# Row moves by small transfers, direct stack writes and a reordered attention in a two-block transformer kernel

## What was changed

Projections: the permutation matmuls go; ScalarE instead issues small transfers (2, 8 or 4 for each tile) that copy the partner rows of `T` into another buffer of `T`, from which VectorE multiplies. Index stage: the stacking matmuls, their copies and the meeting of the engines go; ScalarE writes the rounded rows straight into the stack's partitions, and VectorE the low parts, while the projections run. Four memory blocks run ahead of the first index product. Attention: ScalarE's exponentials come one turn later and VectorE's normalisation two turns after the logits, behind the masks, and the query split comes last in a turn. End of the stick-breaking attention: the low parts of its output are made three steps earlier, by GpSimd and VectorE in turn, and seven of the eight blocks of the second output tile run between the last steps.

```diff
+def swaps(t):
+    step, half, rows = (HD, HD // 8, P) if t >= T_K else (IDX_D, IDX_D // 8, IDX_D if t == T_KI else P)
+    return [(r + a * half, r + (1 - a) * half, half) for r in range(0, rows, step) for a in range(2)]
...
-EARLY_AT = {PAIR_STEPS * (SB_H // 2 - 1) + 10 + 2 * j: j for j in range(EARLY)}
+EARLY_AT = {PAIR_STEPS * (SB_H // 2 - 1) + 7 + 2 * j: j for j in range(EARLY)}
+FIRST_AT = {n + 9: j for n, j in EARLY_AT.items()}
...
 # GpSimd, stick steps
+                    if n in EARLY_AT and EARLY_AT[n] % 2 == 0:
+                        j, k = EARLY_AT[n], Y2_ORDER[EARLY_AT[n]]
+                        pool.wait_ge(parts["y2"][0], j + 1)
+                        pool.tensor_tensor(a_lo[:, k, :], y2_f[:, k, :], a_hi[:, k, :].bitcast(F32), ALU.subtract
+                                           ).then_inc(y2_low, 1)
...
 # TensorE, projections
-                    turn(0, T[:, 0, :], [(0, mats["rep_ki"]), (1, mats["rep_swap_ki"])])
...
-                if t >= 2:
-                    turn(t - 1, T[:, (t - 1) % 2, :], [(t + 1, mats["swap_idx" if t - 1 < T_K else "swap_att"])])
...
-            for n in range(IDX_H + 1):
...
-                    pe.matmul(side[0:STACK, n % 2, c:e], stack_mats[r, m, :], hi[r, c:e], start=True, stop=False)
-                    last = pe.matmul(side[0:STACK, n % 2, c:e], stack_mats[r, m + 1, :], lo[r, c:e], start=False, stop=True)
-                last.then_inc(stacked, 1)
-            pe.wait_ge(stack_copied, IDX_H + 1)
...
+            for b in range(BEFORE_INDEX):
+                memory_block(T_MEM, b)
+            emptied(pe, T_V)
+            for b in range(TB):
+                last = pe.transpose(side[:, 1, b * P:b * P + P], T[:, T_V % 2, b * P:b * P + P], ident[:, :])
+            last.then_inc(att_v_turned, 1)
+            pe.wait_ge(idx_split, 1 + IDX_H)
...
 # TensorE, stick steps
+                if n in FIRST_AT:
+                    j = FIRST_AT[n]
...
+                    product((T_OUT2 + 1) % 2, halves(dense, (U_OUT2 + 1) % 2), a_hi, a_lo, j + 1, begin=j, end=False, order=Y2_ORDER)
...
 # ScalarE
+            def swap_rows(t):
+                act.drain()
+                for to, at_row, rows in swaps(t):
+                    act.dma_start(T[to:to + rows, 3 - t % 2, :], T[at_row:at_row + rows, t % 2, :]).then_inc(swapped[t % 2], 16)
...
-                for n in LOGITS_AT.get(x, ()):
+                for n in LOGITS_AT.get(x - 1, ()):
                     exponentials(n)
...
 # VectorE
-                dve.tensor_tensor(T[:, 2 + t % 2, :], side[:, v % 2, :], rope_tab[:, tab + 1, :], ALU.mult
-                                  ).then_inc(turn_free[v % 2], 1)
+                dve.wait_ge(swapped[c], 16 * sum(len(swaps(u)) for u in range(c, t + 1, 2)))
+                dve.tensor_tensor(T[r, other, :], T[r, other, :], rope_tab[r, tab + 1, :], ALU.mult)
...
+                for n in LOGITS_AT.get(x, ()):
+                    mask(n)
+                for n in LOGITS_AT.get(x - 2, ()):
+                    normalise(n)
                 if x in QUERIES_AT:
                     split_queries(QUERIES_AT[x])
-                for n in LOGITS_AT.get(x, ()):
-                    mask(n)
-                for n in LOGITS_AT.get(x - 1, ()):
-                    normalise(n)
```

More of the change, by code:

```diff
@@ L114 @@
 STACK = 3 * IDX_D
-MATRICES = ("ident", "ones", "swap_att", "swap_idx", "rep_ki", "rep_swap_ki", "causal_q", "strict_q")
+MATRICES = {"ident": 104, "ones": 104.5, "causal_q": 107, "strict_q": 107.5}
+BEFORE_INDEX = 4
+def swaps(t):
+    step, half, rows = (HD, HD // 8, P) if t >= T_K else (IDX_D, IDX_D // 8, IDX_D if t == T_KI else P)
+    return [(r + a * half, r + (1 - a) * half, half) for r in range(0, rows, step) for a in range(2)]
 HEAD_STEPS = 12
@@ L223, in build @@
         T = at("T", [P, 4, S], F32, 88)
-        mats = {name: at(name, [P, P], F32, 104 + 0.5 * n) for n, name in enumerate(MATRICES)}
+        mats = {name: at(name, [P, P], F32, kib) for name, kib in MATRICES.items()}
         ident, ones = mats["ident"], mats["ones"]
@@ L251, in build @@
         m_in = at("m_in", [P, KB, MEM], F32, Y0 + 98)
[L253 to L257, removed]
+        ki_stack = at("ki_stack", [P, S], F32R, Y0 + 106)
         qi_stack = at("qi_stack", [P, IDX_H, IDX_S], F32R, Y0 + 50)
@@ L325, in build @@
         yc_ready = sem("conv_out_ready")
-        turned, roped, turn_free = sem("proj_turned"), sem("proj_rotated"), pair("turn_free")
-        idx_round, idx_split, stacked, stack_copied = (sem("index_rounded"), sem("index_split"), sem("index_stacked"),
-                                                       sem("index_stack_copied"))
+        y2_low = sem("y2_split_by_pool")
+        swapped, roped, wi_turned, att_v_turned, att_v_taken = (pair("proj_rows_swapped"), sem("proj_rotated"),
+                                                                sem("index_weights_turned"), sem("att_values_turned"),
+                                                                sem("att_values_taken"))
+        idx_round, idx_split = sem("index_rounded"), sem("index_split")
         idx_ready, rel_ready, rel_used = sem("index_products"), sem("relu_ready"), sem("relu_used")
@@ L436, in _ @@
             sp.dma_start(small[:, :], io["small"]).then_inc(consts_in, 16)
-            for name in MATRICES[:2]:
+            for name in tuple(MATRICES)[:2]:
                 sp.dma_start(mats[name][:, :], io[name]).then_inc(consts_in, 16)
@@ L444, in _ @@
             sp.dma_start(m_in[:, :, :], io["mem_t"]).then_inc(mem_loaded, 16)
-            for name in MATRICES[2:]:
+            for name in tuple(MATRICES)[2:]:
                 sp.dma_start(mats[name][:, :], io[name]).then_inc(tables_in, 16)
             sp.dma_start(rope_tab[:, :, :], io["rope_tab"]).then_inc(tables_in, 16)
-            sp.dma_start(stack_in[:, :], io["stack_mats"]).then_inc(tables_in, 16)
             with sp.Fori(1, TILES // RAW) as i:
@@ L458, in _ @@
                 sp.dma_start(raw[:, r, :], io["w_stream"][t]).then_inc(weights_loaded[r], 16)
-        CONSTS, TABLES = 16 * 3, 16 * len(MATRICES)
+        CONSTS, TABLES = 16 * 3, 16 * 3
         @block.gpsimd
@@ L686, in _ @@
             spread(0, 0)
[L689 to L698, removed]
             for t in range(T_KI, T_MEM):
@@ L702, in _ @@
                     first_two(t, t, parts["h"][1], lambda: first_sums(1), lambda: spread(0, 1), 4, 7, 0)
-                    pe.wait_ge(tables_in, TABLES)
                     memory_squares()
@@ L714, in _ @@
                     pe.wait_ge(mem_scaled, KB)
-                    turn(0, T[:, 0, :], [(0, mats["rep_ki"]), (1, mats["rep_swap_ki"])])
-                    pe.wait_ge(turn_free[0], 1)
+                    emptied(pe, T_KI)
                     for b in range(TB):
@@ L721, in _ @@
                                          skip_group_check=True)
-                    last.then_inc(turned, 1)
-                if t >= 2:
-                    turn(t - 1, T[:, (t - 1) % 2, :], [(t + 1, mats["swap_idx" if t - 1 < T_K else "swap_att"])])
[L725 to L730, removed]
-            for n in range(IDX_H + 1):
[L734 to L743, removed]
-                    pe.matmul(side[0:STACK, n % 2, c:e], stack_mats[r, m, :], hi[r, c:e], start=True, stop=False)
-                    last = pe.matmul(side[0:STACK, n % 2, c:e], stack_mats[r, m + 1, :], lo[r, c:e], start=False, stop=True)
-                last.then_inc(stacked, 1)
-            pe.wait_ge(stack_copied, IDX_H + 1)
+                    last.then_inc(wi_turned, 1)
             def memory_block(t, b):
@@ L766, in _ @@
                     pe.wait_ge(rel_ready, n - 1)
+                if n == 1:
+                    pe.wait_ge(att_v_taken, 1)
                 for c in range(0, P * (i + 1), 512):
@@ L770, in _ @@
                 last.then_inc(idx_ready, 1)
-                memory_block(T_MEM + n // KB, n % KB)
+                m = n + BEFORE_INDEX
+                if m < IDX_STEPS:
+                    memory_block(T_MEM + m // KB, m % KB)
             pe.wait_ge(rel_ready, IDX_STEPS)
@@ L1050, in _ @@
                     turn_values(*TURN_V[n])
-            pe.wait_ge(v_split, SB_H)
-            pe.wait_ge(y_copied, 2 * SB_H)
[L1054 to L1058, removed]
+                if n in FIRST_AT:
+                    j = FIRST_AT[n]
+                    if j == 0:
+                        pe.wait_ge(v_split, SB_H)
+                        pe.wait_ge(weights_split, T_OUT2 + 2)
+                    pe.wait_ge(parts["y2"][1] if j % 2 else y2_low, j // 2 + 1)
+                    product((T_OUT2 + 1) % 2, halves(dense, (U_OUT2 + 1) % 2), a_hi, a_lo, j + 1, begin=j, end=False, order=Y2_ORDER)
+            pe.wait_ge(y_copied, 2 * SB_H)
+            product(T_OUT2 % 2, halves(dense, U_OUT2 % 2), a_hi, a_lo, EARLY, end=False, order=Y2_ORDER)
+            pe.wait_ge(parts["y2"][1], KB // 2)
+            for n in range(2):
```

(79 more changed lines are left out.)

## The computation

```python
# first block: projections, rotation of q, k, qi, ki, then the index scores and the attention
proj = rms_norm(x, g_mix[l]) @ w_in[l]
q, k, v, qi, ki, wi, conv_in, qc, gate_pre = split_cols(proj, PROJ_SIZES)
q = partial_rope(q.reshape(b, s, N_ATT_HEADS, HEAD_DIM), cos_a, sin_a)     # x1*c - x2*s, x2*c + x1*s
k = partial_rope(...); qi = partial_rope(...); ki = partial_rope(...)
...
rel = jax.nn.relu(jnp.einsum('bqhd,bsd->bqhs', qi_b, ki).astype(jnp.float32))
score = jnp.einsum('bqh,bqhs->bqs', wi_b.astype(jnp.float32), rel) * idx_scale
_, sel = lax.top_k(score, topk)                                             # 256 of up to 1024 keys
logits = ...; p = jax.nn.softmax(logits, axis=-1); o = jnp.einsum('bqgrk,bqkgd->bqgrd', p, v_sel)
...
# second block: stick-breaking attention, then the output projection
mix = merge_heads(stick_breaking_attention(q, k, v))
y = jnp.concatenate([mix, mem_out.astype(mix.dtype)], axis=-1) @ w_out[layer]
```

## Baseline

| | |
|---|---|
| median of 3 runs | 3115.48 us (3112.72 to 3116.6) |
| profiled execution | 3111.55 us, span 3109.8 us |
| TensorE matmul busy | 2907.6 us (93%) |
| VectorE busy | 1689.6 us (54%) |
| ScalarE busy | 789.0 us (25%) |
| GpSimd busy | 1160.1 us (37%) |
| share of the ending chain | TensorE 80%, VectorE 12%, ScalarE 3% |

### Its profile

How to read it: one execution, slowest core, us unless ns; L and a number is a source line. 1 busy time by engine, 2 the same in 40 slices (tenths; PEclk the granted TensorE clock), 3 DMA queues, 4 the chain that set the end, 5 groups by cost and what they waited for, 6 DMA issues and landing times.

```text
span 3109.8 us, 34850 instructions
## 1 busy us (share of the span) xinstructions
PE 2907.6 (93%) x13074; PEld 2347.0 (75%) x13074; DVE 1689.6 (54%) x2299; ACT 789.0 (25%) x1441; POOL 1160.1 (37%) x649
## 2 busy tenths in 40 slices
PE   7987999998899999999999889999798999999997
PEld 5675878886577788888888668878585888888885
DVE  3475899987554423233232638888846233333327
ACT  4055011114622201011020456666613000000003
POOL 2330334442033334333333416555432344433331
PEclk9978999998999999999999999999898999999998
DMA  3110122221051111111111110000020111111111
GB/s 146 41 34 7 48 68 77 79 81 61 1 190 41 41 48 48 47 48 53 47 47 48 62 74 28 21 28 26 16 95 28 48 48 47 47 47 53 48 47 61
DMA packets 45051, 165.37 MB, mean 53 GB/s; under 512 B 4880, under 2 KB 6160, under 8 KB 43920
## 3 DMA queue, kind: packets, MB, share of 16 engines
q1 hardware_dynamic: 37168, 129.31, 12.5%
q10 hardware_dynamic: 7776, 34.61, 2.9%
HBM read 147.12 MB, written 16.78 MB: 53 GB/s over the span
## 4 chain that ended last, share of the span: by engine, by line
PE 80%; DVE 12%; ACT 3%; issue 3%; DVEq 1%; DMA 0%; POOL 0%; ACTq 0%; SPq 0%; POOLq 0%
PE dense L558 21%; PE dense L559 21%; PE dense L562 21%; DVE stay L2060 2%; DVE a_lo L1638 2%; PE dense L978 2%; PE dense L979 2%; PE dense L980 2%; PE dense L598 1%; PE dense L599 1%; PE dense L600 1%; PE side L1016 1%; ACT T L1198 1%; PE side L1005 1%; DVE T L1617 1%
## 5 line engine op out<-in xcount | busy, mean ns | idle before, releaser
L467 POOL TENSOR_TENSOR w_hi<-raw,zero 128x1024 fp32r<-128x1024 f32 x210 | 400.8, 1909 | 1565.6 <-PE dense L562 1298.7
L558 PE MATMUL dense<-a_hi,w_hi 128*128 128x512 f32 x2000 | 783.6, 392 | 14.1 <-DVE T L1791 5.6
L559 PE MATMUL dense<-a_lo,w_hi 128*128 128x512 f32 x2000 | 780.3, 390 | 0.0
L562 PE MATMUL dense<-a_hi,w_lo 128*128 128x512 f32 x2000 | 617.5, 390 | 0.0
L469 POOL TENSOR_TENSOR w_lo<-raw,w_hi 128x1024 fp32r<-128x1024 f32 x210 | 526.1, 2505 | 16.5
L558 PEld LDWEIGHTS dense<-a_hi,w_hi 128*128 128x128 f32 x2000 | 377.0, 188 | 95.8 <-issue 7.7
L559 PEld LDWEIGHTS dense<-a_lo,w_hi 128*128 128x128 f32 x2000 | 376.8, 188 | 79.2 <-issue 1.2
L562 PEld LDWEIGHTS dense<-a_hi,w_lo 128*128 128x128 f32 x2000 | 376.6, 188 | 78.5
L558 PE MATMUL dense<-b_hi,w_hi 128*128 128x512 f32 x832 | 327.2, 393 | 5.2 <-DVE T L1966 2.5
L559 PE MATMUL dense<-b_lo,w_hi 128*128 128x512 f32 x832 | 324.7, 390 | 0.0
L1946 DVE TENSOR_TENSOR x_res<-x_res,dense 128x1024 f32<-128x1024 f32 x100 | 122.0, 1220 | 329.6 <-PE dense L562 328.3
(11 more groups left out here) (277 smaller groups left out, 4360.0 us busy)
## 6 DMA issues: line engine op xcount, KB each, us to landing
raw<-in_w_stream SPq DMA_DIRECT2D x231, 512.0 KB, 3.3
x_in<-in_x_t SPq DMA_DIRECT2D x8, 512.0 KB, 7.4
spill_gate<-T ACTq DMA_DIRECT2D x8, 512.0 KB, 2.6
spill_part<-gates ACTq DMA_DIRECT2D x8, 512.0 KB, 2.6
back<-spill_gate ACTq DMA_DIRECT2D x8, 512.0 KB, 3.7
back<-spill_part ACTq DMA_DIRECT2D x8, 512.0 KB, 4.6
x_res<-in_x_t ACTq DMA_DIRECT2D x2, 2048.0 KB, 9.0
spill_x<-x_res ACTq DMA_DIRECT2D x1, 4096.0 KB, 13.4
```

The source lines that it names most:

```text
L467: pool.tensor_tensor(w_hi[:, r % 2, :], raw[:, r, :], zero[:, 0:1].broadcast_to([P, D]), ALU.add).then_inc(weights_rounded, 1)
L558: pe.matmul(o, w_hi[:, slot, w], hi[:, k, x], start=b == 0, stop=False)
L559: pe.matmul(o, w_hi[:, slot, w], lo[:, k, x], start=False, stop=False)
L562: last = pe.matmul(o, w_lo[:, slot, w], hi[:, k, x], start=False, stop=stop)
```

## Measured

The edit saved 2.3% of the run time.

The kernel after takes 3045.02 us (median of 4 runs, 3044.61 to 3046.05) against 3116.04 us before in the same comparison; the ratio is 0.9774, 95% interval 0.9758 to 0.9791. That is 71 us less. The forecast of 3066 us was 21 us too slow, and its range (3050 to 3084 us) did not hold the time.

The account below looks back on a forecast made before the run. The prediction took TensorE to bound the kernel nearly everywhere. It summed 31 us (projections and index), 10 us (attention) and 8 us (output tile) to 49 us off 3115.5, giving 3066 us, range 3050 to 3084 us.

Parts of the forecast that it names:

- 31 us in the projections and the index stage: Projections and index: avoidable TensorE turns (12 us) and splitting, stacking and copying (19 us) go, together 31 us.
- 10 us in the attention: Attention: later exponentials free ScalarE to copy the turned probabilities, which saves 10 us of TensorE's 17.7 us wait.
- 8 us at the end of the stick-breaking attention: Output tile: seven blocks (9.6 us) move into VectorE-paced steps, four low parts leave VectorE, some returns as delay; 8 us.
- I take 10 us of the 17.7, since TensorE's own work then binds: Attention: of TensorE's 17.7 us wait for copies of turned probabilities only 10 us go, as its own work then binds.
- the later exponentials, which free ScalarE for the copies: Attention: ScalarE stands 41.4 us in wait for masks before its exponentials; making them later frees it for copies, 10 us.
- 12 us for seven permutations: Projections: six tile permutations and the one of ki leave TensorE, about 7 x 1.72 = 12 us.
- 19 us for splitting, stacking and copying: Last permutation to first index product: of 22.4 us, an estimated 3 us remain (turn of v, short wait); 19 us go.
- about as long as forecast: Index scores behind the first index product: paced by VectorE, they stay about as long.
- The rival of the prediction: Projections: small transfers or VectorE's doubled SBUF passes outlast a tile; attention gains nothing; near 3125 us; slower by over 0.2%: 0.03.
- Its 3125 us: Whole kernel: time near 3125 us if transfers or VectorE's SBUF passes outlast a tile and the attention gains nothing.
- seven waits of 6 us: Projections: each of seven tiles waits some 6 us if small transfers or VectorE's doubled SBUF passes outlast a tile.

## Looking back

### Why the prediction was wrong

**The direction was right and the first stage nearly so; the size of the attention was wrong, and that is the main cause of the miss.** The kernel became faster because some 34 us left the projections and the index stage and some 32 us left the attention. The prediction summed three savings: 31 us in the projections and the index stage, 10 us in the attention, 8 us at the end of the stick-breaking attention. The measured change is 71 us. The attention's new order is worth about 32 us: put back alone in the kernel after, it costs 31.9 us (3076.9 against 3045.0 us), and made alone in the kernel before, it gains 31.1 us (3083.5 against 3114.7 us).

**The step that failed: "I take 10 us of the 17.7, since TensorE's own work then binds".** The 17.7 us are what TensorE's matmuls waited for ScalarE's copies of the turned probabilities. Between the first attention logits and the first attention output tile they stood still for 26.5 of 139.4 us before the change: these 17.7 us, 7.6 us for VectorE's masks and 1.2 us for a copy of the attention's output. After it they stand still for 5.3 of 108.0 us, and for the copies not at all (stretch, length, busy us of PE, PEld, DVE, ACT, POOL, then PEclk, DMA share, GB/s; before, then after):

```profile
725.80:865.20 139.40, 112.93 (x504) 77.50 (x505) 75.67 (x211) 87.27 (x203) 10.60 (x9) 0.90 0.07 23
```

```profile
694.70:802.70 108.00, 102.74 (x505) 74.02 (x505) 76.14 (x211) 86.53 (x203) 10.78 (x9) 0.95 0.08 30
```

So all 17.7 us went and not 10, and with them 3.5 us of other waits that the prediction put at nothing. TensorE's own work does bind now, but only after 21.2 us of idle time have gone. And that work itself became shorter, for which the sum had no term: the same matmuls take 102.7 us where they took 112.9 us, 10.2 us less, at a granted clock of 0.95 where it was 0.90. Behind the first 16 to 20 us of the stage, the granted clock is 0.96 with the old order (in the kernel before, and in the kernel after with the old order put back) and 1.00 with the new order (in the kernel after, and in the kernel before with the new order alone). An estimate from the two clocks of the whole stage, a tenth of 139.4 us against a twentieth of 108.0 us, gives the clock at most 8.5 of the 10.2 us; what the others are stays open. A wait that goes can thus give back more than its own length. The weight loads' wait for the same copies, 29.1 us, is no further standstill: all but 0.1 us of the matmuls' 17.7 us lie inside it, and the rest of it runs beside matmuls.

**What blocked was a ring, not ScalarE alone.** The prediction gave the gain to the later exponentials, which free ScalarE for the copies. With the exponentials put back but VectorE's new order kept, the kernel took 3053.9 us; with VectorE's order put back but the exponentials late, 3053.2 us. Each half of the change alone gives about 23 us of the 32. In the old order ScalarE waited 41.4 us for masks ahead of its exponentials, while VectorE waited 20.0 us for ScalarE's rounded queries ahead of those very masks and 13.5 us for exponentials. TensorE waited behind both. Moving one engine's waiting operations to a later place loosens the ring: ScalarE's wait for masks falls to 17.3 us with VectorE's new order alone and to 11.1 us with the late exponentials alone. Moving both leaves 1.1 us of it.

**The projections and the index stage came out as argued, slightly larger.** The prediction took 12 us for seven permutations and 19 us for splitting, stacking and copying, 31 us together. From the memory squares to the first index product the stage went from 107.9 us (old projections, same early mark) to 73.6 us, 34.3 us less. This is read from the traces, as no run put the stage back alone. Part of the surplus is a count: the turn of ki was two products, which took 3.70 us together and not 1.72. The index products behind it, from the first to the last, took 68.5 us where they took 67.0 us, about as long as forecast. TensorE was busy in all of the 73.6 us at a granted clock of 1.00, where it had been busy for 98.7 us at 0.91. The transfers did not hold it up: VectorE's waits for them sum to 4.6 us in this stretch, and none of it stopped TensorE. The rival of the prediction, transfers or VectorE's passes that last longer than a tile, did not happen. Its 3125 us do not follow from its own terms either: seven waits of 6 us against 31 and 8 us saved would have given about 3119 us.

**The early output tile gained about 2 us, where the prediction took 8 us.** With this part put back the kernel took 3047.4 us against 3045.0 us, 2.4 us more, and the intervals overlap. From the first value product of the stick-breaking attention to the second feed-forward, four traces with the new end take 510.0 to 512.3 us and three with the old end 512.2 to 513.8 us. The seven blocks, 9.6 us of TensorE work, did move between the steps. Two costs stand beside them in the trace. First, the four low parts that GpSimd took over last 2.36 to 3.30 us each, and GpSimd also multiplies the stick weights of every step there: at one place GpSimd holds the chain for 11.5 us on end, with one such low part of 2.98 us in the middle. With all low parts on VectorE this stretch takes 508.3 us in one trace, 1.7 to 4.0 us less than in the four, while the time of 3042.5 us against 3045.0 us leaves it open within the intervals. So this cost is likely and not shown. Second, the first two output tiles now end close together. GpSimd begins to split the weights of the third when the first ends, which takes it 1.89 and 2.36 us, and TensorE waits 3.2 us for them, in the kernel after and in the one with the low parts on VectorE alike; with the end put back that wait isn't there. How much the second cost takes was not tried by itself.

In the projections, VectorE now multiplies from SBUF, and GpSimd splits weights beside it. VectorE's product for the rotation of q, with both inputs in SBUF, is made three times in the kernel after: it takes 1.21 us from 133.8 us, where GpSimd stands idle, and 2.92 us from 115.1 and from 126.5 us, where GpSimd splits weights. The Trainium skill, on the page "SBUF — State Buffer", section "Who interferes with whom", says that a VectorE instruction with two SBUF inputs contends with a GpSimd instruction that reads SBUF. The traces agree in these three products. Whether such contention lengthens GpSimd's low parts at the end of the stick-breaking attention, 2.70 us at the median against 1.52 us on VectorE, no run here separates.
